# A hybrid decoder block on eight cores: both mixers of the first two full tiles ahead of their feed-forwards, and another start of the first pass

**Profile.** The page is one execution under the profiler, slowest core; times in us unless marked ns, Lnnn a source line. Parts: engine busy times, 40 slices in busy tenths (PEclk is TensorE's granted clock), DMA queues, the critical chain, the costliest instruction groups (busy, mean ns, idle before and its releaser), DMA issues.

```text
span 2773.8 us, 41646 instructions; the slowest of 8 cores (2754.6 to 2773.8 us)
## 1 busy us (share of the span) xinstructions
PE 2502.5 (90%) x14693; PEld 1384.1 (50%) x14822; DVE 1339.6 (48%) x2371; ACT 1110.5 (40%) x2291; POOL 322.3 (12%) x463
## 2 busy tenths in 40 slices
PE   1888788399999999999999998999999999999988
PEld 0444355245545545545555554554554554554554
DVE  1666345145535535536436445454553553653644
ACT  2775254016415515424424522531641551542322
POOL 2322010002002001101101100200200200110110
PEclk9999989699999999999999999999999999999999
DMA  9999999984574565465556456457457456545544
GB/s 176 167 167 159 197 184 226 153 271 144 192 246 147 197 222 181 179 214 193 182 198 220 168 204 213 164 194 230 149 194 246 145 190 227 183 177 201 170 165 153
DMA packets 117152, 526.12 MB, mean 190 GB/s; under 512 B 8927, under 2 KB 46734, under 8 KB 67545
## 3 DMA queue, kind: packets, MB, share of 16 engines
q1 hardware_dynamic: 72594, 474.43, 50.1%
q0 software_dynamic: 38576, 38.59, 13.0%
q10 hardware_dynamic: 5783, 10.42, 1.3%
HBM read 534.18 MB, written 55.05 MB: 212 GB/s over the span
## 4 chain that ended last, share of the span: by engine, by line
PE 71%; ACT 8%; DMA 8%; DVE 5%; another core or an unknown queue 4%; issue 3%; POOL 2%; ACTq 0%; SPq 0%; POOLq 0%; DVEq 0%
PE ps L164 69%; DMA win<-ct 5%; ACT junk L170 3%; ACT a_e L170 2%; PE ps L167 2%; ACT SC L170 2%; DVE a_B L185 1%; DMA slot<-wsc 1%; DMA fgb<-final_norm_g 1%; DVE H L188 1%; DVE HN L179 1%; POOL sr_o L182 1%; DMA H<-xp 1%; DVE HN L188 1%
## 5 line engine op out<-in xcount | busy, mean ns | idle before, releaser
L164 PE MATMUL ps<-YU,slot 128*128 128x384 bf16 (+3 forms) x3872 | 626.4, 323 | 31.3 <-DMA slot<-wsc 31.3
L164 PEld LDWEIGHTS ps<-YU,slot 128*128 128x128 bf16 x3872 | 378.7, 98 | 278.3 <-issue 33.9
L164 PE MATMUL ps<-slot,U 128*128 128x512 bf16 (+1 forms) x2058 | 465.5, 381 | 6.9 <-DVE sTs L182 1.5
L188 DVE SCALAR_TENSOR_TENSOR a_e<-ps,vec,a_e 128x384 f32<-128x384 f32 (+1 forms) x484 | 293.2, 606 | 307.2 <-ACT a_e L170 298.7
L164 PE MATMUL ps<-U,slot 128*128 128x384 bf16 (+1 forms) x2272 | 391.1, 333 | 40.3 <-DVE HN L188 37.6
L164 PE MATMUL ps<-slot,shared 128*128 128x512 bf16 (+1 forms) x1519 | 341.9, 384 | 27.1 <-DMA slot<-wsc 23.9
L164 PEld LDWEIGHTS ps<-slot,U 128*128 128x128 bf16 (+1 forms) x2112 | 205.7, 98 | 258.1 <-issue 19.8
L164 PEld LDWEIGHTS ps<-U,slot 128*128 128x128 bf16 x2272 | 225.9, 100 | 197.6 <-issue 68.5
L170 ACT ACTIVATE a_e<-ps,vec 128x384 f32<-128x384 f32 (+1 forms) x242 | 160.2, 662 | 380.4 <-PE ps L164 379.2
L170 ACT ACTIVATE junk<-H 128x1024 bf16<-128x1024 f32 x130 | 137.5, 1058 | 366.9 <-DVE H L182 304.0
L164 PEld LDWEIGHTS ps<-slot,shared 128*128 128x128 bf16 (+1 forms) x1552 | 151.9, 99 | 212.9 <-issue 39.0
(11 more groups left out here) (141 smaller groups left out, 2639.8 us busy)
## 6 DMA issues: line engine op xcount, KB each, us to landing
slot<-wsc SPq DMA_DIRECT2D x386, 1024.0 KB, 5.9
wsc<-weights POOLq DMA_DIRECT2D x35, 1024.0 KB, 104.7
slot<-wsc SPq DMA_DIRECT2D x22, 768.0 KB, 5.1
H<-xp SPq DMA_DIRECT2D x10, 1536.0 KB, 18.5
H<-xf SPq DMA_DIRECT2D x10, 1536.0 KB, 15.7
y<-H SPq DMA_DIRECT2D x9, 1536.0 KB, 6.7
win<-ct ACTq DMA_DIRECT2D x10, 240.0 KB, 20.3
win<-ct ACTq DMA_DIRECT2D x10, 196.0 KB
```

Of the source, the lines that this page charges most:

```text
L164: return Step(self, self.engine and self.engine.matmul(*a, **k))
L188: return Step(self, self.engine and self.engine.scalar_tensor_tensor(*a))
```

**Starting point.**

| what | value |
|---|---|
| median of 3 runs | 2782.35 us (2778.35 to 2788.64) |
| the profiled execution | 2775.4 us, span 2773.8 us (slowest of 8 cores; the others from 2754.6) |
| TensorE busy | 2502.5 us, 90% of the span |
| VectorE, ScalarE, GpSimd busy | 1339.6, 1110.5, 322.3 us |
| mean granted TensorE clock of that core | 0.97 |
| in the first 760 us: waits of TensorE for `slot<-wsc` | 57.3 us in 16 waits, longest 14.8 |
| the same between 445 and 600 us | 56.2 us in 15 waits |
| waits of SyncE's queue for `wsc<-weights`, 445 to 600 us | 99.0 us in 9 waits |
| casts, issue to landing | 104.7 us median, 35 pieces of 1 MB |

**Computes.**

```python
u = rms_norm(h, norm_mix_g)
q, k, v, r, a_lr, c_in, g_gla, g_conf = split(u @ w_in)
log_a = log_sigmoid(a_lr @ w_alpha_up + b_alpha) / 16
o = gla_chunked(q * DKH**-0.5, k, v, log_a)      # S_t = diag(alpha_t) S_{t-1} + k_t^T v_t ; o_t = q_t S_t
br_gla = (rms_norm(o) * silu(r)) @ w_gla_o
c = causal_dwconv(c1 * sigmoid(c2), conf_dw_w, conf_dw_b)      # 31 taps
br_conf = silu(layer_norm(c)) @ w_conf_o
h = h + (sigmoid(g_gla) * br_gla + sigmoid(g_conf) * br_conf) @ w_out      # the mixer ends here
u = rms_norm(h, norm_ffn_g)
a, b = split(u @ w_up)                            # 2 x 2816 wide
a = causal_dwconv(a, ffn_dw_w, ffn_dw_b)          # 3 taps
h = h + (silu(a) * b) @ w_down                    # the feed-forward ends here
return rms_norm(h, final_norm_g)[:, N_META:]
```

**Change tried.** The list of pieces is reordered: TA's mixer, values for TB, TB's mixer, TA's feed-forward, TB's feed-forward, values for TC; from TC on it is mixer, values for the next tile, feed-forward, as it was. The five instruction streams follow. The rows of TC, its load of x, its gate and its scans move behind TB's mixer. In the first pass ScalarE takes the decay of tile 0 ahead of the squares of tiles 1 and 2, and GpSimd issues one cast ahead of the first rows where it issued three.

```diff
 def tile_pieces(n):
     names = [('c2', 0), ('c1', 0), ('c2', 1), ('c1', 1), ('k',), ('q',), ('r', 0), ('r', 1)]
     names += [(nm, i) for nm in ('gg', 'gc', 'go', 'co') for i in range(2)] + [('wo', 0), ('wo', 1)]
-        if n + 1 < NT:
-            names += [('v', 0), ('v', 1)]
-        return names + [('up', i) for i in range(11)] + [('dn', g, j) for g in range(2) for j in range(3)]
+        return names
...
 for n in range(NP, NT):
     order += [(n, name) for name in tile_pieces(n)]
+        if n == TA:
+            order += [(n, name) for name in value_pieces]
+        elif n == TB:
+            order += [(TA, name) for name in feed_pieces] + [(TB, name) for name in feed_pieces + value_pieces]
+        else:
+            order += [(n, name) for name in (value_pieces if n + 1 < NT else []) + feed_pieces]
...
+            if n == TA:
+                tensor_v(pe, TB, 0)
+                tensor_v(pe, TB, 1)
+            elif n == TB:
+                tensor_transposes(pe, 'h', TA, HN, lambda b: hn_l.at((TA, b)))
+                tensor_up(pe, TA)
+                tensor_down(pe, TA, 0)
+                tensor_down(pe, TA, 1)
+                tensor_transposes(pe, 'h', TB, HN, lambda b: hn_l.at((TB, b)))
+                tensor_up(pe, TB)
+                tensor_transposes(pe, 'u', TC, XN, lambda b: xn_l.at((TC, b)))
+                tensor_down(pe, TB, 0)
+                tensor_alr(pe, TC)
+                tensor_down(pe, TB, 1)
+                tensor_z(pe, TC)
+                tensor_v(pe, TC, 0)
+                tensor_v(pe, TC, 1)
...
-            for n in range(3):
-                scalar_prefix_squares(act, n)
+            scalar_prefix_squares(act, 0)
             scalar_u(act, 0, (0, 2))
             scalar_gate_logs(act, 0)
             scalar_prefix_decays(act, 0)
+            scalar_prefix_squares(act, 1)
             scalar_u(act, 1, (0, 2))
+            scalar_prefix_squares(act, 2)
...
-            pool_casts(pool, left, 3)
+            pool_casts(pool, left, 1)
...
+                if n == TB and name == ('up', 3):
+                    store_y(sp, TA)
+                    load_x(sp, TC)
```

More of the change, by code:

```diff
@@ L225, in build_program @@
     NT = NP + len(full)
+    TA, TB, TC = NP, NP + 1, NP + 2
     def tokens(n):
@@ L253, in tile_pieces @@
         names += [(nm, i) for nm in ('gg', 'gc', 'go', 'co') for i in range(2)] + [('wo', 0), ('wo', 1)]
-        if n + 1 < NT:
-            names += [('v', 0), ('v', 1)]
-        return names + [('up', i) for i in range(11)] + [('dn', g, j) for g in range(2) for j in range(3)]
+        return names
+    feed_pieces = [('up', i) for i in range(11)] + [('dn', g, j) for g in range(2) for j in range(3)]
+    value_pieces = [('v', 0), ('v', 1)]
     order = [(0, ('k',)), (NP, ('v', 0)), (NP, ('v', 1))]
@@ L668, in tensor_full @@
             if n + 1 < NT:
-                tensor_transposes(pe, 'u', n + 1, XN, lambda b: xn_l.at((n + 1, b)))
+                if n != TB:
+                    tensor_transposes(pe, 'u', n + 1, XN, lambda b: xn_l.at((n + 1, b)))
             for i in range(2):
@@ L672, in tensor_full @@
             tensor_conv_transposes(pe, n)
-            if n + 1 < NT:
+            if n + 1 < NT and n != TB:
                 tensor_alr(pe, n + 1)
@@ L681, in tensor_full, with tensor_up @@
                             lambda kc: mg_l.at((n, kc)))
[L682 to L686, removed]
+            if n == TA:
[15 more added lines that the diff above has]
+                tensor_v(pe, TC, 1)
+            else:
+                if n + 1 < NT:
+                    tensor_v(pe, n + 1, 0)
+                tensor_transposes(pe, 'h', n, HN, lambda b: hn_l.at((n, b)))
+                if n + 1 < NT:
+                    tensor_v(pe, n + 1, 1)
+                tensor_up(pe, n)
+                tensor_down(pe, n, 0)
+                tensor_down(pe, n, 1)
+        def tensor_up(pe, n):
             F = ffn_tokens(n)
@@ L699, in tensor_full, with tensor_down @@
                 release[i] = ('ub', n, m)
+        def tensor_down(pe, n, g):
             fb = [(b, j * 128, 128) for j, b in enumerate(ffn_blocks(n))]
-            for g in range(2):
-                tensor_rows(pe, n, [('dn', g, j) for j in range(3)], lambda b: ('dn', n, g, b), fb, act_chunk,
-                            lambda kc: ps.drained(('ub', n, kc)))
+            tensor_rows(pe, n, [('dn', g, j) for j in range(3)], lambda b: ('dn', n, g, b), fb, act_chunk,
+                        lambda kc: ps.drained(('ub', n, kc)))
         def scalar_program(act):
@@ L789, in scalar_gate_logs @@
                 elif n > NP:
-                    act.wait_ge(*(fS_l.at((n - 2, NFC - 1)) if n > NP + 1 else scan_l.at((NP, 3))))
+                    act.wait_ge(*(fS_l.at((n - 1 if n == TC else n - 2, NFC - 1)) if n > TB else scan_l.at((NP, 3))))
                 elif n:
@@ L870, in scalar_gates @@
                 key = (nm, n, c)
-                if n > NP:
+                if n == TB:
+                    act.wait_ge(*mg_l.at((TA, 7)))
+                elif n > TB:
                     act.wait_ge(*ps.filled(('dn', n - 1, 1, 2)))
@@ L886, in scalar_full @@
             TT = tokens(n)
-            if n > NP:
+            if n > TB:
                 scalar_final_squares(act, n - 1)
@@ L892, in scalar_full @@
                     if n > NP:
-                        act.wait_ge(*ps.filled(('Th', n - 1, 3)))
+                        act.wait_ge(*ps.filled(('To' if n == TB else 'Th', n - 1, 3)))
                     act.activation(out=HN[0:size, b, g * 512:(g + 1) * 512], in_=psb[ps.bank(key)][0:size, 0:512],
@@ L910, in scalar_full @@
                 scalar_state(act, n + 1, 0)
[L911 to L916, removed]
+            if n + 1 < NT and n != TB:
+                scalar_x_squares(act, n + 1)
             scalar_gates(act, n, 'gc', 0, sg2)
@@ L939, in scalar_full, with scalar_x_squares, scalar_h_squares @@
                 t.then_inc(*ps.drain(key))
-            if n + 1 < NT:
+            if n + 1 < NT and n != TB:
                 scalar_gate_logs(act, n + 1)
                 scalar_decays(act, n + 1)
+            if n == TA:
+                scalar_v(act, TB, 0)
+                scalar_v(act, TB, 1)
+            elif n == TB:
+                scalar_h_squares(act, TA)
+                for j in (0, 2):
+                    scalar_u2(act, TA, j)
+                scalar_h_squares(act, TB)
+                scalar_taps(act, TA)
+                for j in (0, 2):
+                    scalar_u2(act, TB, j)
+                scalar_final_squares(act, TA)
+                scalar_taps(act, TB)
+                scalar_u(act, TC)
+                scalar_gate_logs(act, TC)
+                scalar_decays(act, TC)
+                scalar_v(act, TC, 0)
+                scalar_v(act, TC, 1)
+            else:
+                scalar_h_squares(act, n)
+                if n + 1 < NT:
+                    scalar_v(act, n + 1, 0)
+                for j in (0, 2):
+                    scalar_u2(act, n, j)
+                if n + 1 < NT:
+                    scalar_v(act, n + 1, 1)
+                scalar_taps(act, n)
+            if n + 1 == NT:
+                scalar_final_squares(act, n)
+        def scalar_x_squares(act, n):
+            act.wait_ge(*x_in[n % 2].at(n))
+            for b in range(3):
+                act.wait_ge(*sq_last(n - 1, b))
+                act.activation(out=junk[:, :], in_=H[n % 2][:, b, :], func=AF.Square,
+                               accum_out=ssum['u'][:, b:b + 1]).then_inc(*sq_x.inc((n, b)))
+        def scalar_h_squares(act, n):
             for b, (off, size) in enumerate(blocks(n)):
@@ L946, in scalar_full @@
                     act.wait_ge(*sq_h.at((n, b - 1)))
+                elif n == TA:
+                    act.wait_ge(*sq_o.at((TB, 2, 3)))
+                elif n == TB:
+                    act.wait_ge(*r_set.at(('h', TA)))
+                    act.wait_ge(*sq_h.at((TA, 2)))
                 elif n + 1 < NT:
@@ L950, in scalar_full, with scalar_taps @@
                                accum_out=ssum['h'][0:size, b:b + 1]).then_inc(*sq_h.inc((n, b)))
[L951 to L956, removed]
+        def scalar_taps(act, n):
             F = ffn_tokens(n)
@@ L971, in scalar_full @@
                                    func=AF.Silu)._wait_ge(*ps.drained(('ua', n, q))).then_inc(*fS_l.inc((n, q)))
-            if n + 1 == NT:
-                scalar_final_squares(act, n)
+                if n == TB and m == 14:
+                    scalar_x_squares(act, TC)
         def sq_last(n, b):
-            return sq_x.at((n + 1, b - 1)) if b else sq_o.at((n, 2, 3))
+            return sq_x.at((n + 1, b - 1)) if b else sq_y.at((TA, 2)) if n == TB else sq_o.at((n, 2, 3))
         def scalar_final_squares(act, n):
@@ L980, in scalar_final_squares @@
                 act.wait_ge(*ps.drained(('dn', n, 1, b)))
-                act.wait_ge(*(sq_y.at((n, b - 1)) if b > ffn_blocks(n)[0] else sq_h.at((n, 2))))
```

(94 more changed lines are left out.)

**Outcome.** The edit saved 1.0% of the run time.

| kernel | median, us | ratio to the kernel before, 95% interval |
|---|---|---|
| before | 2782.35 | 1 |
| changed | 2749.58 (2746.60 to 2751.91, 4 runs) | 0.9896 (0.9879 to 0.9914) |

The change wins 1.04%, some 29 us of 2782.35. The forecast was 2732 us, 50 us won, with a range from 2712 to 2758 us.

A forecast was written before the change was run, and what follows sets the result against it. The prediction took TensorE, busy 90% of the span, to set the end, starved for casts in TA's feed-forward. It summed 67 us won, near 20 lost and 3 won in the first pass to 2732 us, range 2712 to 2758.

The forecast's parts named there:

- The gain of the new order: TA's feed-forward: takes 128 us, 60 bare; TB's mixer, already cast, fills the starved time, 67 us won.
- The cost of the contention: From TB's mixer to TC's hand-over: three things take back near 20 us of the 67 won.
- TB's mixer with its windows loading amid casts: TB's mixer: its conv windows now load amid casts, as TA's did at 328 to 362 us; 10 us lost.
- The late last pieces: End of TA's feed-forward: 18 slot loads push the last cast from 565 to about 618 us; some 5 us lost.
- The hand-over to TC: Between feed-forwards: the third tile's x load, finish and gate now sit there; estimated 5 us lost.
- The strongest rival: TB's mixer: saturated DMA starves it at 0.5 busy share, costing 110 us, about 2825 us; slower given 0.04.
- The first-pass term: First pass: tile 0's earlier decay shortens it by perhaps 10 us, the DMA bound swallows most; 3 us won.

**Why the forecast of 2732 us came out at 2749.58.**

**The main cause.** The kernel before left TensorE waiting 56.2 us for weight pieces in the feed-forward of the first full tile (TA; TB and TC are the two after it), as their casts to bf16 weren't done: SyncE's queue, which loads the pieces, stood 99.0 us waiting for casts. The new order of the pieces puts the mixer of TB, whose pieces are cast, into that time. With that order as the only difference the kernel took 0.9812 (0.9789 to 0.9834) of the time before, 52 us less, and on core 0 neither wait was left. That the order gains by nothing but the wait for casts is borne out by leaving out the casts of the feed-forward pieces, whose loads then bring other pieces: the changed kernel is then 15 us slower than the old order (2704.34 against 2691.31 us, ratios 0.9759 and 0.9706). The first-pass part of the change (tile 0's decay ahead of the squares of tiles 1 and 2, and one first cast in place of three) takes 23 of the 52 us back: with it the ratio is 0.9896.

**The gain of the new order: right.** The forecast took 128 us for the starved feed-forward against 60 bare, and had 67 us won. With the new order alone it took 61 us, so 67 were won there.

**The cost of the contention: about right as a sum.** It had 20 us lost with the new order, 47 left; 52 were measured. The terms: TB's mixer with its windows loading amid casts was put at 10 us. It ran from 573.6 to 705.5 us before (the forecast had read 573 to 701, with 17 us of work on TC in it), which less 14.4 us of work on TC is 118, and from 438.4 to 571.0 us with the new order alone, 133: so 15, with 8.5 us of it a wait for windows. The late last pieces were put at 5 us. They cost at most 3: TA's feed-forward took 61 us, 1.5 of them TB's transposes, and 57.6 in the old order with the feed-forward casts left out. The hand-over to TC was put at 5 us. TB's feed-forward took 90.7 us with 3.7 us of TC's rows and gate in it, 86.4 before: under 1 us. These make 19 us on core 0, and 67 less the measured 52 makes 15. That the sum came out near 20 owes something to luck, as the first term was too small and the other two too large.

**The way to lose: it didn't come.** The strongest rival was that full DMA engines starve TB's mixer at the busy share of 0.5 of the starved stretches. It was busy 115.17 of 132 us at a DMA share of 1.03. SyncE's slot loads kept landing beside the casts: in those 132 us 18 of them landed after 13.1 us (median), against 5.3 over the whole run, while a cast took 117.1 (core 0). The Trainium skill says in DMA: Bandwidth & Descriptors, section Queues, rings and completion order, that each DMA engine takes turns between the queue rows that have work for it, a packet at a time. The trace agrees in so far as neither queue stopped for the other; it doesn't show single packets.

**The first pass: the step that failed.** The forecast said that the earlier decay of tile 0 shortens the first pass by perhaps 10 us, of which the DMA bound swallows most, and booked 3 us won. It gave the one cast in place of three no term at all. In its place the runs show two losses.

First, the single cast. In the kernel before the DMA engines are busy at a share near 1 from the start to 565 us, and TA's feed-forward waits for the last of the casts among that work. With one cast queued they run dry: the share falls to 0.65 in the first 50 us. In the new order with the squares first, going from three casts to one took the waits for slots from none to 17.4 us. The first full tile did start 8 us sooner, 276.2 against 284.4, so of its harm only 5 us were left by the ratios (0.983, two runs, against 0.9812).

Second, the earlier decay. It lengthens the first pass: beside three casts the first full tile starts at 291.8 us with it and at 284.4 without, and the kernel took 0.9859 against 0.9812, 13 us more. ScalarE takes its work in order, so the squares of tile 1, which ran at 36.4 us with the new order alone, stand behind the chain of tile 0 and run at 53.2 in the changed kernel. GpSimd's queue shows what hangs on them. In the changed kernel (core 0), its rows of tiles 0 and 1 and the casts:

```profile
4.50 0.93 POOL L200 DMA_DIRECT2D wsc<-weights  x1
...
39.19 2.23 POOL L179 TENSOR_SCALAR HN<-H,sr_u 128x1024 bf16<-128x1024 f32 x2
...
58.27 3.30 POOL L179 TENSOR_SCALAR XN<-H,sr_u 128x1024 bf16<-128x1024 f32 x3
61.52 1.73 POOL L200 DMA_DIRECT2D wsc<-weights  x2
```

and with the new order of the pieces alone:

```profile
4.50 2.66 POOL L200 DMA_DIRECT2D wsc<-weights  x3
36.02 2.23 POOL L179 TENSOR_SCALAR HN<-H,sr_u 128x1024 bf16<-128x1024 f32 x2
41.52 3.31 POOL L179 TENSOR_SCALAR XN<-H,sr_u 128x1024 bf16<-128x1024 f32 x3
44.77 1.73 POOL L200 DMA_DIRECT2D wsc<-weights  x2
```

Tile 1's rows, the next two casts, and the load of x that needs tile 1's buffer (at 61.80 us against 45.06) all come 17 us later. These two kernels differ in the number of first casts as well; with three in both, the decay alone moves tile 1's rows from 41.52 to 63.73 us. Meanwhile the DMA engines idle, as the DMA view of the first 110 us in 40 slices shows, in the changed kernel (core 1) and in the one before (core 0):

```profile
DMA  0999999999138000880000049999999899999899
```

```profile
DMA  0999999999999999999999999999999999999999
```

The gain at the head was there: tile 0's decay began at 50.4 us in the changed kernel and at 68.5 with the new order of the pieces alone. It bought nothing: tile 4 then waited 17 us for its x, whose load went out at 73 us, and its rows began at 95.9 us (core 1), against 96.9 in the kernel before. Together, on top of the new order, the two parts cost 23 us (0.9896 against 0.9812), and on the old order 30 us (1.0108). Singly they cost 5 and 13; whether the 5 us between their sum and 23 are real stays open, as they are within the intervals.

So the mechanism of the gain and its size were right and the time fell inside the range. The first-pass term, booked at 3 us won, measured 23 us lost, 26 us off; the new order gave back 5 of it, 52 won where 47 were forecast. The 21 left are the 50 us of the forecast less the 29 of the measured ratio.

**What to carry to other kernels.**

Where the start of a kernel is limited by a queue of work that can't be hurried, such as casts, price each change by what it does to the fill of that queue: 30 us of idle DMA engines in the first 100 us showed up as some 20 us more of waits of the matrix engine hundreds of microseconds later (20.1 in the old order, 20.9 in the new). Fill the time of a shortage with work whose inputs are there, and keep the queue full from the first microsecond. An instruction pulled forward on an engine that works in order pushes others back; ask which load or transfer hangs on those.

**What was not expected of the hardware.**

The x loads of the first pass felt the casts strongly. In the chain of waits (start, length, what) of the new order with one first cast and the squares first, tile 2's x stands with 6.4 us:

```profile
42.74 6.40 DMA H<-xp
```

With three first casts and nothing else changed it stands with 18.2 (core 1 has 6.3 and 16.4):

```profile
38.44 18.23 DMA H<-xp
```

TensorE's granted clock fell with the waits and rose as they went: 0.76 in the starved stretch of the kernel before, 0.86 in TA's feed-forward of the changed kernel, and 0.97 in the same work with the new order alone, where it was busy 60.76 of 61 us. Of the up pieces before, the one behind the wait of 14.81 us took TensorE 5.92 us where the first ones took 3.67. So a wait costs more than its own length: TA's feed-forward took 87 us in the changed kernel, of which 19.5 are waits and some 61 the work at the higher clock; the 6 us left go with the lower clock, which was not tried by itself.
